# First output projection units two a visit, loads behind them sooner, and one chain step a visit in the tail

**Trace summary.** How to read it: one execution, slowest core, us unless ns; L and a number is a source line. 1 busy time by engine, 2 the same in 40 slices (tenths; PEclk the granted TensorE clock), 3 DMA queues, 4 the chain that set the end, 5 groups by cost and what they waited for, 6 DMA issues and landing times.

```text
span 881.3 us, 11246 instructions; the slowest of 8 cores (875.8 to 881.3 us)
## 1 busy us (share of the span) xinstructions
PE 742.4 (84%) x4651; PEld 458.7 (52%) x4651; DVE 310.6 (35%) x574; ACT 256.6 (29%) x425; POOL 44.6 (5%) x68
## 2 busy tenths in 40 slices
PE   4989899999999999999999979999666666666665
PEld 4667788987777877557788443333111111111111
DVE  4676877649654595336444220000000000000000
ACT  5765566635343453323353111000000000000000
POOL 2500010001000011000001000000000000000000
PEclk9999999999999999999999969999999999999999
DMA  9935577766344541567899999999999999999996
GB/s 268 329 111 151 157 232 231 219 220 209 121 118 122 158 120 55 186 215 245 292 339 339 313 339 325 339 335 342 325 342 339 337 334 338 337 338 333 339 342 206
DMA packets 42387, 227.88 MB, mean 259 GB/s; under 512 B 5675, under 2 KB 6059, under 8 KB 22881
## 3 DMA queue, kind: packets, MB, share of 16 engines
q1 hardware_dynamic: 38912, 222.84, 76.8%
q10 hardware_dynamic: 3425, 4.33, 2.2%
HBM read 226.59 MB, written 0.56 MB: 258 GB/s over the span
## 4 chain that ended last, share of the span: by engine, by line
PE 55%; DMA 32%; DVE 8%; ACT 2%; issue 2%; SPq 0%; ACTq 0%; DVEq 0%
PE psum L752 12%; PE psum L739 10%; PE psum L740 8%; PE psum L741 8%; DMA tokens<-in_w_down 8%; DMA big_raw<-in_w_gate_up 7%; DMA w_raw<-in_w_gate_up 4%; DMA out_raw<-in_w_gate_up 4%; DMA rows_raw<-in_w_down 4%; DMA big_raw<-in_w_down 4%; DMA tokens<-in_x_t 2%; DVE w_lo L1536 2%; PE psum L903 1%; PE psum L757 1%; PE psum L758 1%
## 5 line engine op out<-in xcount | busy, mean ns | idle before, releaser
L739 PE MATMUL psum<-x_hl,w_hi 128*128 128x512 f32 x288 | 122.2, 424 | 18.5 <-DVE x_hl L1542 10.8
L1536 DVE TENSOR_TENSOR w_lo<-w_raw,w_hi 128x1024 fp32r<-128x1024 f32 x88 | 107.8, 1228 | 50.3 <-ACT w_hi L1195 49.3
L1195 ACT ACTIVATE w_hi<-w_raw 128x1024 fp32r<-128x1024 f32 (+1 forms) x104 | 102.7, 988 | 75.0 <-PE psum L758 31.6
L1892 DVE TENSOR_TENSOR work<-psum,work 128x256 f32<-128x256 f32 x11 | 4.7, 425 | 317.0 <-ACT work L1516 317.0
L740 PE MATMUL psum<-x_hl,w_hi 128*128 128x512 f32 x288 | 114.1, 396 | 0.0
L752 PE MATMUL psum<-big_raw,work 128*64 128x512 f32 x360 | 86.0, 601 | 32.1 <-DMA big_raw<-in_w_gate_up 18.0
L741 PE MATMUL psum<-x_hl,w_lo 128*128 128x512 f32 x224 | 88.7, 396 | 0.0
L1511 ACT ACTIVATE work<-psum,small 128x512 f32<-128x512 f32 x11 | 7.6, 687 | 263.0 <-PE psum L752 263.0
L739 PEld LDWEIGHTS psum<-x_hl,w_hi 128*128 128x128 f32 x288 | 54.8, 190 | 37.8 <-issue 20.4
L752 PEld LDWEIGHTS psum<-big_raw,work 128*64 128x64 f32 x360 | 24.0, 136 | 88.8 <-issue 59.4
L740 PEld LDWEIGHTS psum<-x_hl,w_hi 128*128 128x128 f32 x288 | 55.2, 192 | 8.1
(11 more groups left out here) (329 smaller groups left out, 1102.0 us busy)
## 6 DMA issues: line engine op xcount, KB each, us to landing
w_raw<-in_w_proj SPq DMA_DIRECT2D x96, 512.0 KB, 4.8
big_raw<-in_w_gate_up SPq DMA_DIRECT2D x28, 1024.0 KB, 33.6
big_raw<-in_w_down SPq DMA_DIRECT2D x17, 1024.0 KB, 34.5
tokens<-in_w_gate_up SPq DMA_DIRECT2D x16, 1024.0 KB, 32.6
out_raw<-in_w_gate_up SPq DMA_DIRECT2D x11, 1024.0 KB, 34.5
split_raw<-in_w_gate_up SPq DMA_DIRECT2D x10, 1024.0 KB, 32.8
w_raw<-in_w_gate_up SPq DMA_DIRECT2D x6, 1024.0 KB, 37.1
own_raw<-in_w_gate_up SPq DMA_DIRECT2D x6, 1024.0 KB, 33.1
```

The lines of the kernel that those rows point to most:

```text
L739: mm(dst, ahi, bhi, start=first, stop=False)
L1195: fn(split_slots(u)[0], split_raw_unit(u), ACT.Copy).then_inc(hi_done, 1)
L1536: tt(lo, split_raw_unit(u), hi.bitcast(F32), ALU.subtract).then_inc(lo_done, 1)
L1892: tt(act_prod[:, c % 2], turned[:, :, 1, :], silu_gate, ALU.mult).then_inc(sem("act_mult"), 1)
```

**Old kernel.**

| | before |
|---|---|
| time, median of 2 runs | 882.17 us (881.89 to 882.45) |
| profiled execution, its own time | 883.11 us |
| its span on the slowest core | 881.3 us |
| spans of the cores | 875.8 to 881.3 us |
| PE busy | 742.4 us (84%) |
| DVE, ACT busy | 310.6 us (35%), 256.6 us (29%) |
| read from HBM | 226.59 MB |
| chain that ended last | PE 55%, DMA 32%, DVE 8% |

**Reference program.**

```python
u = rms_norm(h, norm_mix);  p = u @ w_in                      # x is (512, 2048) float32
o_fox = forgetting_attention(rms_norm(fq), rms_norm(fk), fv, log_f)            # 6 heads
o_gdn = gated_deltanet(gqkv, gz, ga, gb, conv, a_log, dt_bias, out_norm)       # 6 heads, chunks of 64
o_mem = memory_attention(rms_norm(mq), rms_norm(mk), mv)                       # 4 heads
# inside gated_deltanet, a forward scan over the chunks:
def step(state, inp):
    u_i, w_i, qg_i, at_i, kd_i, gl_i = inp
    v_new = u_i - w_i @ state
    o = qg_i @ state + at_i @ v_new
    state = state * exp(gl_i) + kd_i^T @ v_new
    return state, o
# ...
o_gdn = rms_norm(o, out_norm) * silu(z)
mix = concat([o_fox, o_gdn, o_mem])
h = h + mix @ w_out                                           # 2048 x 2048
gate, up = split(rms_norm(h, norm_ffn) @ w_gate_up)           # 2048 x 11264
h = h + (silu(gate) * up) @ w_down                            # 5632 x 2048
```

**Change tried.** The units of the first two passes of the output projection go two a visit, the second pass five visits sooner. Loads 4 to 14 are issued behind earlier projection blocks. The list of places is reordered from load 22 on. The chain of the last DeltaNet pair takes a step in every visit, so there are 245 visits and not 251. In this last pair the output products of a chunk are made as soon as the chunk is, in banks 4 to 6, and not all at the end.

```diff
-CHAIN_SLOW = 12
-CHAIN_AT = [END_VISIT0 + v + (v // 2 if v < CHAIN_SLOW else CHAIN_SLOW // 2) for v in range(GDN_VISITS)]
-N_VISITS = CHAIN_AT[-1] + 1
+N_VISITS = END_VISIT0 + GDN_VISITS
...
-PASS_VISITS = [[VPG * 11 + 2 + i for i in range(6)], [VPG * 11 + 9 + i for i in range(6)], [VPG * 12 + 8] * 2,
+PASS_VISITS = [[VPG * 11 + 2 + i // 2 for i in range(6)], [VPG * 11 + 6 + i // 2 for i in range(6)], [VPG * 12 + 8] * 2,
                [VPG * 12 + 11] * 2]
...
-SECOND = ["split2", "spare", "ring0", "extra0", "extra1", "own0", "own1", "ring1", "part0", "own2", "rows0", "big0",
+SECOND = ["split2", "spare", "ring0", "extra0", "extra1", "own0", "part0", "own1", "rows0", "ring1", "own2", "big0",
          "big1", "big2", "big3", "big4", "split0", "part1", "big5", "split1", "big6", "big7"]
-ROUND = ["split2", "spare", "ring0", "extra0", "work0", "part2", "extra1", "own0", "own1", "ring1", "part0", "own2",
-         "rows0", "big0", "big1", "big2", "big3", "big4", "split0", "part1", "big5", "split1", "big6", "big7"]
+ROUND = ["work0", "split2", "spare", "ring0", "extra0", "part2", "extra1", "own0", "part0", "own1", "rows0", "ring1",
+         "own2", "big0", "big1", "big2", "big3", "big4", "split0", "part1", "big5", "split1", "big6", "big7"]
...
-LOADS_AT = {52: [0], 56: [1], 60: [2], 64: [3], 90: [4], 91: [5, 6], 92: [8, 9, 10], 93: [11], 94: [12, 13], 95: [7]}
+LOADS_AT = {52: [0], 56: [1], 60: [2], 64: [3], 90: [4, 5, 6], 91: [8, 9, 10], 92: [11, 12, 13], 94: [7], 95: [14]}
...
+        def o_of(p):
+            return o_ps if p < N_PAIRS - 1 else [t[:, 0:OWN] for t in T[0:2]]
+
+        def or_of(p):
+            return or_ps if p < N_PAIRS - 1 else T[2][:, 0:P]
...
-                if n == N_GROUPS - 1 and v >= 0:
-                    v = CHAIN_AT.index(t) if t in CHAIN_AT else -1
...
-                    else:
-
-                        for i in range(NCH):
+
+                    last_pair = p == N_PAIRS - 1
+                    if last_pair and c < NCH - 1 or c == 0:
+                        for i in range(NCH - 1, -1, -1) if not last_pair else [NCH - 1, c] if c == NCH - 2 else [c]:
                             for a, s in enumerate(rows):
-                                last = mm(o_ps[a], vb[s, i], b_sb[s, i], start=(i == 0), stop=(i == NCH - 1))
+                                last = mm(o_of(p)[a], vb[s, i], b_sb[s, i], start=(i == NCH - 1), stop=(i == 0))
+                    if c == 0:
                         last.then_inc(sem("o_ready"), 1)
...
                 if v == 34:
+                    if p < N_PAIRS - 1:
+                        pe.wait_ge(sem("o_squared"), p + 1)
+                    mm(or_of(p), K["ones"], q_sq2.rearrange("p a t -> p (a t)"), start=True, stop=False)
                     pe.wait_ge(sem("o_squared"), p + 1)
-                    mm(or_ps, K["ones"], q_sq2.rearrange("p a t -> p (a t)"), start=True, stop=False)
-                    mm(or_ps, K["ones"], o_sq, start=False, stop=True).then_inc(sem("or_sum"), 1)
+                    mm(or_of(p), K["ones"], o_sq, start=False, stop=True).then_inc(sem("or_sum"), 1)
```

More of the change, by code:

```diff
@@ L1398, in gdn_side @@
                     for i in range(2):
-                        last = fn(o_sq[:, OWN * i:OWN * i + OWN], o_ps[i], ACT.Square)
+                        last = fn(o_sq[:, OWN * i:OWN * i + OWN], o_of(p)[i], ACT.Square)
                     last.then_inc(sem("o_squared"), 1)
@@ L1403, in gdn_side @@
                     flat = orn.rearrange("p a t -> p (a t)")
-                    link(fn(flat, or_ps, ACT.Ln, scale=1.0 / HD, bias=K["eps_o"]))
+                    link(fn(flat, or_of(p), ACT.Ln, scale=1.0 / HD, bias=K["eps_o"]))
                     fn(flat, flat, ACT.Exp, scale=-0.5).then_inc(sem("or_ready"), 1)
@@ L1780, in gdn_side @@
                     for i in range(2):
-                        last = tt(mix[:, MIX.index(("gdn", 2 * p + i)), :], o_ps[i], orn[:, i], ALU.mult)
+                        last = tt(mix[:, MIX.index(("gdn", 2 * p + i)), :], o_of(p)[i], orn[:, i], ALU.mult)
                     last.then_inc(sem("gdn_mixed"), 1)
```

**After the run.** The edit hardly moved the run time (-0.22%).

The change takes 879.91 us (median of 21 runs) against 881.86 us (median of 20 runs) for the kernel before: a ratio of 0.9978, 95% interval 0.9971 to 0.9985, or about 2 us. In a later measurement the same two kernels stood at 877.82 and 881.75 us, a ratio of 0.9956 (0.9943 to 0.9968). It is faster in both, by 2 and by 4 us; why the two sizes differ is open. The chip of the first measurement is not known.

What follows compares the result with a forecast made beforehand. The prediction took the kernel as bound by its weight stream from about 440 us on. A kept gain of 1 to 2 us from earlier loads, with 0 for tail and places, gave 882.2 - 1.5, about 880.5 us, range 873 to 887.

Steps and rivals of the forecast that it cites:

- what bounds the kernel: From about 440 us to the end: bound by the weight stream, so only bytes brought into idle DMA time move the end.
- the loads brought forward: In 350 to 400 us: only loads 12 and 13 cross 398 us, from 399 to about 380 us, some 4.6 us of transfer.
- where they are lost: Just ahead of 425 us: loads into x's freed place wait for TensorE; most of 4.6 us becomes idle, 1 to 2 kept.
- my strongest way to a slower kernel: In 440 to 465 us: denser chain steps delay value units' places, DMA engines idle 5 us or more, giving 887 us.
- the denser chain adds nothing: In the tail: six visits fewer, first FFN units 5 to 10 us sooner, but they wait for the same stream: 0.
- the new order of places adds 0: Where chain steps lengthen the value products' visits: the reordered places keep the queue fed, counted as 0.

**Why the prediction had the time right and two of its steps wrong.**

I had predicted 880.5 us with a range of 873 to 887, as the sum of a gain of 1 to 2 us from the loads that are issued sooner and nothing from the denser chain at the end. The time is 879.91 us. The sum hit because larger terms of both signs stand behind it, and that is luck.

**Right: what bounds the kernel.** It was said to be bound by its weight stream from 440 us on, so that only bytes brought forward count. The bytes that the kernel and its variants had moved by 540 us account for each measured time within about 1 us. TensorE is on the chain that ended last up to 602 us before and 574 us after, and the stream from there; but in 540 to 700 us the DMA engines of both kernels have no idle time to speak of (0.0 and 0.2 us, mean of the cores), so both move the same 53.9 MB a core there.

**Right in kind, a little small: the loads brought forward.** I counted the two value-weight loads 12 and 13, 4.6 us. The idle time of 350 to 400 us fell from 20.6 to 15.2 us, by 5.4 us. With these two loads alone put back behind a later projection block, the bytes of 350 to 430 us were 18.3 MB a core and not 19.4.

**Wrong: where they are lost.** I had most of them turn into idle time ahead of 425 us, since the last two loads into the freed place of x, and all behind them, issue at the same moment there. They do issue at the same moment (424.3 for 424.8 us), but idle time in 400 to 430 us rose by just 1.2 us, from 3.6 to 4.8. I had taken a DMA share below 1 (0.87 in 420 to 440 us) for a queue that runs empty. It didn't. The windows of core 3, before and then after, and the time from issue to landing (last number, us) of the two loads issued at 425 us:

```profile
420.00:430.00 10.00, 9.12 (x41) 6.43 (x42) 5.02 (x10) 1.88 (x3) 0.73 (x2) 1.00 0.74 249
...
big_raw<-in_w_out SPq DMA_DIRECT2D x2, 1024.0 KB, 13.2
```

```profile
420.00:430.00 10.00, 9.12 (x44) 6.71 (x41) 5.35 (x10) 1.39 (x3) 1.39 (x2) 1.00 0.96 317
...
big_raw<-in_w_out SPq DMA_DIRECT2D x2, 1024.0 KB, 7.5
```

The lead lived on as a shorter queue and was lost further on, in two places:

- With the old, spread chain it is lost at the chain's end. The load into a place that the last DeltaNet pair still uses waits for that pair's last product, 15 us in an ordered queue. With the earlier loads and the output units two a visit, but the chain as before, the DMA engines ran dry there (share 0.16 in 515 to 520 us on core 3, 5.4 us idle in 500 to 540 us over the cores), and no gain can be told: ratio 0.9993, interval 0.9985 to 1.0002.
- With the dense chain, half of it is lost at the units that multiply with the value weights. They take 4.2 and not 3.1 us a visit, and the last of them frees its place 5.7 us later; the shorter queue runs empty, 2.7 us idle in 430 to 500 us where there was none. Without the earlier loads the same dense chain left that stretch as it was (23.4 MB both), so it is the two together. That denser chain steps would delay these units and leave the DMA engines idle was my strongest way to a slower kernel, put at 5 us or more in 440 to 465 us; it is in the result, at half the size and mostly in 460 to 500 us.

**Wrong: the denser chain adds nothing.** I had argued that an FFN that starts 5 to 10 us sooner only waits for the same stream. It does start 7.7 us sooner. But the chain's end is also what one load, and all loads behind it, wait for. The wait fell from 15.6 to 6.6 us. With the output units and the loads where they had been, the new chain still gave ratios of 0.9977 and 0.9986 on two chips, and the bytes of 500 to 540 us show it: 13.73 for 12.93 MB a core, and 13.62 for 13.09.

**Right, within what was run: the new order of places adds 0.** The new chain without the new order had a ratio of 0.9974 (0.9962 to 0.9986) on one chip, with it 0.9977 (0.9966 to 0.9989) on another. With the earlier loads, the old order was not run.

**Main cause.** The kernel is faster because the last DeltaNet pair ends 8.3 us sooner, with a chain step in every visit and the output products made as soon as their chunk is. That shortens the wait that blocks the load queue from 15.6 to 6.6 us, and more bytes are moved by 540 us. This alone, without the earlier loads, was worth 1.6 to 2.3 us on three chips; the whole change was worth 2.0 and 3.9 us in two measurements. The earlier loads bring 1.62 MB, or 4.8 us, forward; the denser chain gives half back, and 0.81 MB of the lead is left at 500 us, where the old chain's end would have taken it (11.54 MB moved in 500 to 540 us and not 12.93). What this lead adds to the time is less certain. On one chip the whole change had a ratio of 0.9956 and the change without the output units two a visit and the earlier loads 0.9986, with intervals that don't meet. On another chip the change with loads 12 and 13 alone put back, which has hardly any lead (18.26 MB in 350 to 430 us for 18.02 before), had 0.9967, no worse than the 0.9977 without all the early edits.

**Open.** The change measured 0.9978 and 0.9956 in two measurements, with intervals that don't meet, and no trace says why. The gain of the new chain alone too was 1.6 to 2.3 us by chip. An earlier start of the FFN, an earlier release of that one place and a higher granted clock of TensorE behind it (1.00 and not 0.86 in 520 to 540 us on core 3) come together in every kernel run here and weren't separated, nor was the denser chain from the earlier output products. With the chain spread as before and these products early, the wait was 12.7 us and the bytes of 500 to 540 us were as many as with the dense chain (13.79 MB a core), though less had been moved before (40.8 for 41.6 MB in 350 to 500 us). So how much of the gain the products bring without the denser chain is open. That the lag of the value units comes from the dense chain is read from the trace alone: the kernel with the chain spread again met another wait (12.4 us for a place of the new order).

The Trainium skill, page "Perfetto Trace Analysis", section "Identifying the Most-Contended Engine", says that the DMA is to be judged by HBM utilization and not by occupancy. This case agrees: the kernel before has a DMA share of 1.00 in 440 to 460 us and in 480 to 500 us on core 3, and moves 340 and 314 GB/s.

**What to carry to other kernels.**

In a kernel bound by one load stream, add up bytes by stretch for each version: a lead counts only if it outlives every later wait of the issuing queue, so look for the longest of those waits first. Compare variants on one chip, as differences of 0.2% did not carry over here. Order places by when they really come free; one place that waits for the end of a long dependent chain blocks all behind it. Before dropping a part of a change that measured as nothing alone, try it with the other part: one may make a lead and the other remove the wait that would eat it. Here one comparison on one chip supports that, and a variant with hardly any lead that gained 2.7 us on another does not.

**What the runs showed of the hardware.**

A DMA share somewhat below 1 doesn't mean an empty queue: with a share of 0.74 in 420 to 430 us, the loads issued at 425 us still took 13.2 us to land, where the same loads took 7.5 us with a share of 0.96 in the other kernel. And bytes can fall short while the share is nearly full: behind the 16 us without an issue, the kernel before moved 308 GB/s at a share of 0.96 in 520 to 540 us on core 3, the one with the denser chain 339 at 1.00. What a wait of the issuing queue costs went with what was still queued: a wait of 15.5 us left 1.1 us idle in 500 to 540 us over the cores, and one of 15.2 us left 5.4 us where 1.7 MB more had been moved by 500 us.

The same kernel took 881.9, 876.5 and 881.8 us in three measurements, the last two on different chips. The first 350 us, which no edit touches, don't show why: 62.2, 62.6 and 62.3 MB a core, while kernels on one chip spread from 62.4 to 62.7. In 540 to 700 us, with the DMA engines never idle, it moved 53.9, 54.6 and 54.3 MB, one execution each.
